# Two panels instead of one multiplied with the unnormed sum behind each inner layer norm

**Profile.** How to read it: one execution, slowest core, us unless ns; L and a number is a source line. 1 busy time by engine, 2 the same in 40 slices (tenths; PEclk the granted TensorE clock), 3 DMA queues, 4 the chain that set the end, 5 groups by cost and what they waited for, 6 DMA issues and landing times.

```text
span 2304.3 us, 45801 instructions
## 1 busy us (share of the span) xinstructions
PE 2276.5 (99%) x18624; PEld 2243.2 (97%) x18624; DVE 1365.0 (59%) x1507; ACT 1003.7 (44%) x1235; POOL 20.4 (1%) x40
## 2 busy tenths in 40 slices
PE   8999999999999999999999999999999999999997
PEld 8999999999999999999998899999999999999997
DVE  4544454444655679999975447895444454445554
ACT  4434344443444454444543454554444343434333
POOL 1000000000000000000000000000000000000001
PEclk9999999999999999999999999999999999999999
DMA  7655656565555677989988855556656555555553
GB/s 232 190 177 180 182 175 181 174 187 178 180 182 177 200 248 254 333 281 345 319 301 304 285 165 177 179 158 184 190 173 183 182 180 177 180 183 176 181 183 112
DMA packets 231579, 474.13 MB, mean 206 GB/s; under 512 B 17856, under 2 KB 19968, under 8 KB 231456
## 3 DMA queue, kind: packets, MB, share of 16 engines
q1 hardware_dynamic: 226032, 465.49, 63.0%
q0 software_dynamic: 1472, 4.38, 0.6%
q10 hardware_dynamic: 3952, 2.51, 0.3%
HBM read 467.88 MB, written 4.43 MB: 205 GB/s over the span
## 4 chain that ended last, share of the span: by engine, by line
PE 92%; DVE 7%; issue 1%; ACT 0%; DMA 0%; DVEq 0%; SPq 0%; ACTq 0%
PE ps L565 30%; PE ps L566 30%; PE ps L567 30%; DVE w_lo L1232 2%; PE ps L794 1%; DVE y_norm L1280 1%; DVE x_lo L1293 1%; DVE scores L1504 1%; DVE kv_ring L1498 0%; DVE y L1275 0%; PE ps L723 0%; DVE z_c L1651 0%; PE ps L693 0%; DMA w_raw<-in_ffn_w_gate 0%; PE ps L665 0%
## 5 line engine op out<-in xcount | busy, mean ns | idle before, releaser
L1232 DVE TENSOR_TENSOR w_lo<-w_raw,w_hi 128x1024 fp32r<-128x1024 f32 x752 | 914.8, 1223 | 841.1 <-ACT w_hi L906 838.1
L906 ACT ACTIVATE w_hi<-w_raw 128x1024 fp32r<-128x1024 f32 x752 | 792.2, 1059 | 1067.0 <-PE ps L567 1031.5
L565 PE MATMUL ps<-x_hi,w_hi 128*128 128x264 f32 x3968 | 1135.8, 286 | 13.3 <-DVE x_lo L1288 8.5
L566 PE MATMUL ps<-x_lo,w_hi 128*128 128x264 f32 x3968 | 1130.5, 285 | 0.0
L567 PE MATMUL ps<-x_hi,w_lo 128*128 128x264 f32 x3968 | 1130.4, 285 | 0.0
L565 PEld LDWEIGHTS ps<-x_hi,w_hi 128*128 128x128 f32 x3968 | 750.5, 189 | 27.2 <-issue 18.2
L566 PEld LDWEIGHTS ps<-x_lo,w_hi 128*128 128x128 f32 x3968 | 749.2, 189 | 0.0
L567 PEld LDWEIGHTS ps<-x_hi,w_lo 128*128 128x128 f32 x3968 | 747.7, 188 | 0.0
L566 PE MATMUL ps<-h_lo,w_hi 128*128 128x264 f32 x1408 | 401.6, 285 | 0.0
L567 PE MATMUL ps<-h_hi,w_lo 128*128 128x264 f32 x1408 | 400.4, 284 | 0.0
L565 PE MATMUL ps<-h_hi,w_hi 128*128 128x264 f32 x1408 | 399.2, 284 | 0.0
(11 more groups left out here) (239 smaller groups left out, 1292.5 us busy)
## 6 DMA issues: line engine op xcount, KB each, us to landing
w_raw<-in_ffn_w_gate SPq DMA_DIRECT2D x176, 512.0 KB, 3.7
w_raw<-in_ffn_w_up SPq DMA_DIRECT2D x176, 512.0 KB, 3.9
w_raw<-in_ffn_w_down SPq DMA_DIRECT2D x176, 512.0 KB, 3.7
w_raw<-in_w_in SPq DMA_DIRECT2D x160, 512.0 KB, 4.9
kv_ring<-in_cache_k SPq DMA_DIRECT2D x64, 512.0 KB, 5.5
kv_ring<-in_cache_v SPq DMA_DIRECT2D x64, 512.0 KB, 6.2
w_raw<-in_w_o SPq DMA_DIRECT2D x32, 512.0 KB, 4.0
w_raw<-in_w_conv_out SPq DMA_DIRECT2D x16, 512.0 KB, 5.1
```

The costliest lines, as they stand in the source:

```text
L565: nc.tensor.matmul(acc, wh, hi[:, kt], start=(kt == 0), stop=False)
L566: nc.tensor.matmul(acc, wh, lo[:, kt], start=False, stop=False)
L906: nc.scalar.activation(w_hi[:, s], w_raw[:, s], ACT.Copy).then_inc(w_hi_ready, 1)
L1232: V.tensor_tensor(w_lo[:, s], w_raw[:, s], w_hi[:, s].bitcast(F32), ALU.subtract).then_inc(w_lo_ready, 1)
```

**Old kernel.**

| what | before |
|---|---|
| median of three runs | 2306.89 us |
| profiled execution, its time | 2306.44 us |
| its span in the profile | 2304.3 us |
| TensorE (PE) busy | 2276.5 us, 99% |
| VectorE (DVE) busy | 1365.0 us, 59% |
| ScalarE (ACT) busy | 1003.7 us, 44% |
| mean granted clock of TensorE | 0.997 |
| query broadcast, issue to landing, median | 5.9 us |

**Computes.**

```python
x = layer_norm(ALPHA * x + 0.5 * swiglu(x, ffn1...), ln_g[0], ln_b[0])
z = x @ w_in                     # 2048 x 10240: q, k, v, conv, gates
...                              # attention, short conv, gates -> merged
x = layer_norm(ALPHA * x + merged @ w_o, ln_g[1], ln_b[1])
x = layer_norm(ALPHA * x + 0.5 * swiglu(x, ffn2...), ln_g[2], ln_b[2])

def swiglu(x, w_gate, w_up, w_down):
    return (silu(x @ w_gate) * (x @ w_up)) @ w_down
def layer_norm(x, g, b):
    return (x - mean(x)) * rsqrt(var(x) + eps) * g + b
```

**Patch.** The second panel behind each inner norm is multiplied with the unnormed sum as well, into the other banks, and gets its own combining with mean and deviation. Seven of the eight normed pairs are made during these two panels, with extra weight halves between them; the eighth comes behind the second panel. Behind norm 2 the combined gate waits in a buffer of its own (`first_gu`) until the up panel is combined too. The turning of the queries to tokens moves two chunks back (`Q_TURN` 0 to 2). The diff, cut to its core:

```diff
@@ -360,6 +363,7 @@
         CONSTS, MADE = 16 * 7, 10
         SHIFT_AFTER, SUMS_AFTER = 1, 1
         RAW_STEPS = DT + 2
+        PAIRS_EARLY = PAIRS - 1
 
 
         PANELS = []
@@ -374,7 +378,7 @@
 
 
 
-        Q_TURN, K_TURN, V_TURN, LAMBDA_SUM = 0, 2 * K_CH, 4 * K_CH, 8
+        Q_TURN, K_TURN, V_TURN, LAMBDA_SUM = 2, 2 * K_CH, 4 * K_CH, 11
         PAGES_K, STEP_PAGES = B * PAGES, SEQS
         K_MULT = [9 + 3 * j // 2 if j < 50 else 84 + 19 * (j - 50) // 10 for j in range(PAGES_K)]
         SOFTMAX = [K_MULT[PAGES_K // 2 - 1] + 2, K_MULT[-1] + 2]
@@ -647,15 +651,16 @@
 
             def first_panels(k):
 
-                for c in range(K_CH):
+                for banks, c in itertools.product(range(2), range(K_CH)):
                     pe.wait_ge(w_lo_ready, n.add() + RING)
                     s = (n.n - 1) % RING
-                    late = 1 if KC * (c + 1) <= LATE else 2
-                    pe.wait_ge(raw_ready, RAW_STEPS * (k - 1) + KC * (c + 1) + late)
+                    if banks == 0:
+                        late = 1 if KC * (c + 1) <= LATE else 2
+                        pe.wait_ge(raw_ready, RAW_STEPS * (k - 1) + KC * (c + 1) + late)
                     for m in range(MC):
                         if c == 0:
-                            bank_free(0, m, None, None)
-                        acc = ps[:, m, 0:RAW]
+                            bank_free(banks, m, (ln_var, k) if banks == 1 else None, None)
+                        acc = ps[:, MC * banks + m, 0:RAW]
                         for kk in range(KC):
                             kt = c * KC + kk
                             hi, lo = raw[:, raw_slot(kt, 0)], raw[:, raw_slot(kt, 1)]
@@ -667,19 +672,20 @@
                             mm.then_inc(w_used, 1)
                         elif c == K_CH - 1:
                             mm.then_inc(tile_done, 1)
-                    if c == SUMS_AFTER:
+                    if banks == 0 and c == SUMS_AFTER:
                         pe.wait_ge(ln_partial, 2 * k)
                         pe.wait_ge(out_of[1], uses[1](MC))
                         all_features(MC, one_sum[:], True, True).then_inc(ln_sums, 1)
                         all_features(MC + 1, sq_sum[:], True, True).then_inc(ln_sums, 1)
-                panel(1, x_hi, x_lo, K_CH, ready=x_split(k * DT), first_bank=(ln_var, k))
 
             def ffn(k, ready, norm):
                 if k == 1:
                     side_by_side(x_hi, x_lo, K_CH, x_split(ready))
                 else:
                     first_panels(k)
-                pairs(FFN_PAIRS - 1, x_hi, x_lo, K_CH)
+                    for banks in range(2):
+                        panel(banks, x_hi, x_lo, K_CH, ready=x_split(ready) if banks == 0 else None)
+                pairs(FFN_PAIRS - k, x_hi, x_lo, K_CH)
                 done = 1 + FFN_PAIRS * (k - 1)
                 out_and_norm(norm, h_hi, h_lo, H_CH, ready=lambda kt: (h_ready, done + kt // MC + 1))
 
@@ -800,7 +806,7 @@
 
                 if x == Q_TURN:
                     pe.wait_ge(out_of[1], uses[1](MC))
-                    pe.wait_ge(first_out, MC)
+                    pe.wait_ge(first_out, 2 * MC)
                     to_tokens(z_q, 2, 4)
                     to_tokens(z_q, 0, 6)
                 if x == Q_TURN + 2:
@@ -882,7 +888,7 @@
                     pe.wait_ge(yc_ready, 2)
                 hi, lo = (yc_hi, yc_lo) if name == "conv_out" else (x_hi, x_lo)
                 for c in range(chunks):
-                    panel_chunk(0, hi, lo, c, chunks)
+                    panel_chunk(0, hi, lo, c, chunks, ready=x_split(DT) if x < K_CH else None)
                     middle(x)
                     x += 1
             pairs(OUT_PAIRS, o_hi, o_lo, A_CH, ready=lambda kt: (o_split, kt // KC + 1))
@@ -944,13 +951,11 @@
                     nc.scalar.activation(raw[:, raw_slot(t, 0), 0:N], y[:, t], ACT.Copy,
                                          scale=ln_g[:, k - 1, t:t + 1]).then_inc(raw_hi_ready, 1)
 
-            def first_panel_out(k, func, dst):
-
-                at_.skip_panel(0, K_CH)
+            def first_panel_out(banks, func, dst):
+
                 for m in range(MC):
-                    sc.wait_ge(first_scaled, MC * (k - 1) + m + 1)
-                    nc.scalar.activation(dst[:, m], dst[:, m], func, scale=-1.0, bias=first_wg[:, m, 1:2]
-                                         ).then_inc(first_out, 1)
+                    sc.wait_ge(first_scaled, scaled.add())
+                    nc.scalar.activation(dst[:, m], dst[:, m], func, bias=first_wg[:, banks, m, 1:2]).then_inc(first_out, 1)
 
             def ffn_pair(i, before, chunks):
 
@@ -970,12 +979,19 @@
                 if k == 0:
                     split_with_x()
                     ffn_pair(0, 2, 2 * K_CH - 1)
+                    pairs_before = 1
                 else:
-                    first_panel_out(k, ACT.Silu, hid)
-                    up_out(0, 4, K_CH)
-                with loop(sc, FFN_PAIRS - 1, *at_.steps(K_CH), (panels_h, 1)) as i:
+                    at_.skip_panel(1, K_CH)
+                    split_hi(1)
+                    h_high(0, (first_up, MC))
+                    split_hi(2)
+                    hi_pair(k, PAIRS - 1)
+                    split_hi(K_CH - 1 - 3)
+                    ffn_pair(1, K_CH + 1, K_CH)
+                    pairs_before = 2
+                with loop(sc, FFN_PAIRS - pairs_before, *at_.steps(K_CH), (panels_h, 1)) as i:
                     split_hi(K_CH - 1)
-                    ffn_pair(i + 1, K_CH + 1, K_CH)
+                    ffn_pair(i + pairs_before, K_CH + 1, K_CH)
                 out_and_norm(norm, H_CH)
 
             def square(tiles):
@@ -1019,9 +1035,17 @@
                     sc.wait_ge(ln_var, k)
                     nc.scalar.activation(rstd[:], sq_sum[:], ACT.Sqrt, bias=eps[:, 0:1]).then_inc(ln_std, 1)
                     split_hi(1)
-                    for i in range(PAIRS):
+                    for i in range(PAIRS_EARLY):
                         hi_pair(k, i)
-                        split_hi(1)
+                        split_hi(2 if i in (1, 3, 4) else 1)
+                        if i == 3:
+                            at_.skip_panel(0, K_CH)
+                            if k == 1:
+                                first_panel_out(0, ACT.Identity, z_q)
+                            else:
+                                first_panel_out(0, ACT.Silu, first_gu[:, 0])
+                            split_hi(1)
+                    split_hi(1)
                     return
                 sc.wait_ge(ln_sums, 2 * k - 1)
                 nc.scalar.activation(mean_sq[:], ps[:, 0, 0:N], ACT.Square, scale=1.0 / D).then_inc(ln_mean_sq, 1)
@@ -1058,9 +1082,7 @@
             sc.wait_ge(made, MADE)
             sc.wait_ge(const_in, CONSTS)
             ffn(0, norm=1)
-            first_panel_out(1, ACT.Identity, z_q)
-            split_hi(4)
-            take_out(1, K_CH, ACT.Copy, lambda m: z_q[:, MC + m])
+            at_.skip_panel(1, K_CH)
 
             def prompt_exp(h):
                 sc.wait_ge(sc_max, h + 1)
@@ -1112,6 +1134,11 @@
             assert n.n == CHUNKS_BEFORE + LEAD, n.n - CHUNKS_BEFORE
             for x in range(LEAD, MIDDLE + LEAD):
                 split_hi(1)
+                if x == LEAD:
+                    first_panel_out(1, ACT.Identity, z_q[:, MC:AT])
+                for i in range(PAIRS_EARLY, PAIRS):
+                    if x == LEAD + 1 + i - PAIRS_EARLY:
+                        hi_pair(1, i)
                 if x - LEAD + 1 in ends:
                     out_of_panel(*PANELS[ends.index(x - LEAD + 1)][:2])
                 if x == Q_TURN + LEAD + 1:
@@ -1331,27 +1358,38 @@
                 v.wait_ge(ln_std, k)
                 then(V.reciprocal(rstd[:], rstd[:]))
                 v.wait_ge(ln_var, k)
-                then(V.tensor_tensor(mean_rstd[:], mean[:], rstd[:], ALU.mult))
+                then(V.scalar_tensor_tensor(mean_rstd[:], mean[:], -1.0, rstd[:], ALU.mult, ALU.mult))
                 split_lo(1)
-                for i in range(PAIRS):
+                for i in range(PAIRS_EARLY):
                     centre(i)
                     scale_x(k, i)
                     split_lo(1)
                     lo_pair(k, i)
-
-            def first_panel_out(dst):
+                    if i in (1, 3, 4):
+                        split_lo(1)
+                    if i == 3:
+                        dst = z_q[:, 0:MC] if k == 1 else first_gu[:, 0]
+                        first_panel_out(0, dst)
+                        first_means(0, dst, first_scaled)
+                        split_lo(1)
+                split_lo(1)
+
+            def first_panel_out(banks, dst):
 
                 at_.chunks.add(K_CH)
                 at_.tiles.add(MC - 1)
-                out_n[0].add(MC)
+                out_n[banks].add(MC)
                 v.wait_ge(w_used, at_.chunks())
-                then(V.tensor_copy(first_wg[:], ps[:, 0:MC, N:RAW]))
```

(64 more changed lines are left out.)

**After the run.** Run time stayed within half a per cent, down by 0.28%.

The changed kernel takes 2299.86 us (median of nine runs, 2299.38 to 2300.66) against 2306.60 us of the kernel before (nine runs, 2305.59 to 2307.08): 6.74 us less, a ratio of 0.9972 with a 95% interval of 0.9964 to 0.9981. The profiled execution took 2299.71 us, with a span of 2297.9 us against 2304.3 us.

A forecast was written before the change was run, and what follows sets the result against it. TensorE, busy for 99% of the span, was taken to bound the kernel; 7 us regained against about 0.4 us for each of two wider panels was stated as net 6.3 us less: 2300.6 us, 8 in 10 between 2299.0 and 2303.8.

The forecast's parts named there:

- VectorE is late with low halves, and that is all that stops TensorE: Around each inner norm: six TensorE waits, 4.8 us; a normed pair costs VectorE 3.50 us a chunk against some 2.9 us.
- spreading the pairs over sixteen chunks makes the waits go: Behind each inner norm: seven pairs over sixteen chunks need about 37 us of VectorE in about 46 us, so waits go.
- 7 us of TensorE's time come back: Around the inner norms: matmuls lost in 15 us give about 4.6 and 3.1 us, taken as 7 us.
- two more panels of 266 columns cost 0.8 us: Second panel behind each inner norm: 192 products start 0.123 us apart instead of 0.121, about 0.4 us a panel.
- VectorE may stand some 5 us for the query: At the later query turning: VectorE may stand some 5 us; if TensorE stopped, about 2312 us; held unlikely, slower 0.04.
- a stream without gaps need not see the lower clock: Around the first norm: the clock of 0.89 after the 1.9 us gap need not occur without gaps; included in 4.6 us.

**Why the prediction was right.**

The main cause of the measured outcome is that VectorE gets its work in an order in which it never is late with the low half of a weight chunk. TensorE is busy for 99% of the span, and before the change it stopped six times, 4.8 us in all, each time for a low half, around the two inner norms; after the change it does not stop there at all, and the kernel takes 2299.86 us instead of 2306.60 us. That the forecast of 2300.6 us came so close is partly luck, as two errors in it cancelled.

- **The step "VectorE is late with low halves, and that is all that stops TensorE": right.** With the mean's subtraction left out of the kernel before, which makes VectorE's pairs shorter, all six waits went and the time fell to 2298.1 us. That run makes the normed tiles come sooner too; the next one shows that these were not the cause.
- **The step "spreading the pairs over sixteen chunks makes the waits go": right, but the lead was counted too large.** With both panels multiplied with the unnormed sum but the pairs left in one run, the waits came back (4.3 us) and the kernel took 2307.7 us. The form of the second panel alone gains nothing; it only makes room for the spreading. Where the eighth pair stands does not matter: with all eight spread in front the kernel took 2300.05 us. The count of 37 us of VectorE's work in 46 us left out what VectorE does before the first pair, the mean, the deviation and the last unnormed tiles. In the trace it is busy for 45.16 of the 48.70 us from the first unnormed product to the end of the second panel, at both norms, and of the 9 us that seemed free 2.45 us were left at the end.
- **The step "7 us of TensorE's time come back": mechanism right, size too small.** Counting matmuls in 15 us had given 4.6 and 3.1 us, and this was cut to 7 us for records that might be missing. The stretches without waits show 4.74 and 3.20 us, 7.94 us together, so the cut was wrong. Of this, 3.2 us at each norm fit the longer distances between products around the waits, and the other 1.5 us the lower clock behind norm 1.
- **The step "two more panels of 266 columns cost 0.8 us": nearly right.** They cost 0.52 and 0.49 us. The forecast's own terms, 7 us less 0.8 us, give 6.2 us and not the 6.3 us that it states.
- **What no step had: tiles moved far from the change.** A small buffer that doubled moved the hidden tiles and others by 32 bytes, and the end of each down projection became 0.57 and 0.56 us longer. With nothing but that shift in the kernel before, the stretch went from 187.45 to 188.02 us, and the span grew by 1.2 us. This loss and the cut of the gain cancel. By these terms, with 1.01 us for the wider products and 1.19 us for the shift (the span's 1.2 us, summed from its stretches), the change itself gives 7.94 - 1.01 - 1.19 = 5.74 us; 6.4 us of span were measured, of which some 0.5 us come from a start of the span with fewer products 0.22 us apart in that execution. The time fell by 6.74 us, as 0.3 us more lie outside the span, for which no run gives a reason.
- **The step "VectorE may stand some 5 us for the query": too large.** It stood 0.94 us, and TensorE did not notice. The query's turning moved two chunks back, some 5.8 us, but TensorE was about 4 us earlier by then, and the copy came only 1.8 us later than before (848.08 us instead of 846.32 us).
- **The step "a stream without gaps need not see the lower clock": borne out.** In the traces there are seven gaps of about 1.9 us (two each in the kernel before, in the same moved by 32 bytes and in the one with unspread pairs, one in the one without the mean's subtraction behind norm 2); behind three of them, all at norm 1, products ran 0.22 us apart for some 3 us, and behind four, one of them at norm 1, they stayed at 0.12 us. In nine passages over a norm without a gap the granted clock was 1.00. At 0.22 us, 264 columns run at 1.2 GHz. What decides whether the clock falls behind such a gap stays open. The Trainium skill, in "TensorE: Matmul & The Clock Gate" under "What's actually happening", says that the number of slow matmuls at a kernel's start differs from run to run; the traces fit that as far as they go, with 13 to 24 products 0.22 us apart at the start, but each of the eight is of another kernel.

**What to carry to other kernels.**

When the bounding engine waits for a helper engine only in one place, compare what the helper does per unit of the bounding engine's work there: 3.50 us of VectorE for each 2.9 us of TensorE used up the ring's lead in eight chunks. It was the order of the helper's work that decided, so a rearrangement of the main stream pays only through the room that it makes for that order. After such a change look also at the stretches that it did not touch, since a buffer that grows moves all that lies behind it.

**What the runs showed of the hardware.**

- The place of the moving tiles in SBUF, 32 bytes on or back, changes the pace of products with them: the rest of a down projection took 187.43 to 187.46 us in four traces (three with the place of the kernel before, one 64 bytes behind it) and 188.00 to 188.02 us in the four with the tiles 32 bytes behind it. By starts over 180 us of it, a product took 0.1218 us against 0.1221 us. In the output projection the same 32 bytes made a stretch 0.22 us shorter (64.68 us against 64.90 us). Why was not tried.
- Products of 266 columns cost 0.52 and 0.49 us more per 192 than those of 264, that is 2.6 to 2.7 ns each. They also read other tiles, so this is the price of the form and not of two columns alone.
- A gap of 1.9 us was followed by some 3 us at half the clock (products 0.22 us apart instead of 0.12 us) in three cases of seven.
